# A decoder layer step: projection gate tiles moved into the decode attention, with earlier loads and packed sample rows

### What does this kernel compute?

```python
ada = jax.nn.silu(c) @ w_ada + b_ada
shift, scale, gate = jnp.split(ada, 3, axis=-1)
h = _rmsnorm(x, norm_g) * (1.0 + scale[:, None]) + shift[:, None]
q_a, kv_a, g_a, z_a, qkv_b, a_b, b_b, z_b, gm = jnp.split(h @ w_in, split_pts, axis=-1)
o_a = nsa(q_a, kv_a, g_a, caches) * jax.nn.silu(z_a)
o_b, conv_new, s_new = gdn(qkv_b, a_b, b_b)   # with its own norm
o_b = o_b * jax.nn.silu(z_b)
gm_a, gm_b = jnp.split(jax.nn.sigmoid(gm), 2, axis=-1)
m = gm_a * (o_a @ w_o_nsa) + gm_b * (o_b @ w_o_gdn)
y = _rmsnorm(x + gate[:, None] * (m @ w_out), final_g)
```

### What was edited?

- The two modulation tiles of the output gate (w_ada blocks 4 and 5) are computed inside the token product, after its eighth tile, in a PSUM bank not yet in use. The bias adds of the other four are placed between the feature scalings on VectorE, five of eight modulations go to ScalarE (before: four), and the sample columns to GpSimd.
- The 32 sample rows of the token product, and of the last product with w_out, are computed as four partial sums over two of the eight feature tiles each, in four 32-row strips of the PSUM bank, and added by one matmul with a constant matrix.
- The second group's selected keys have their own buffer, loaded during the prompt attention; its values go into the buffer of the first group's keys, and the window keys and values take the place of q.
- Block 10 of w_feat (two of the four z tiles of the GDN projection) is loaded at the end of the prompt attention and multiplied in the decode attention, in 48 matmuls of 352 columns spread over TensorE's stream. The GDN projection computes two z tiles instead of four.
- The scan's decode states are kept in the qkv buffer, cleared tile by tile. The first output weights load during the scan. The transposes of the GDN output stand between the matmuls of the second product.

```diff
 # stage_input
-                for n in range(6):
+                for n in range(4):
...
-                dve.wait_ge(rstd_ready, 1)
-                for k in range(KT):
-                    dve.tensor_tensor(hT[:, k, :], hT[:, k, :], rstd, ALU.mult).then_inc(scaled, 1)
...
-                for n in range(4):
-                    add_bias(n)
+                add_bias(0)
+                add_bias(1)
+                dve.wait_ge(rstd_ready, 1)
+                scale(range(0, 3))
+                add_bias(2)
+                scale(range(3, 5))
+                add_bias(3)
+                scale(range(5, 6))
                 dve.wait_ge(ada_t, 1)
...
+                scale(range(6, KT))
...
+                for k in range(ON_ACT, KT):
+                    dve.tensor_scalar(hT[:, k, 0:SEQ], hT[:, k, 0:SEQ], modA[:, k, 8:9], modB[:, k, 8:9], ALU.mult, ALU.add)
+            @block.gpsimd
+            def _(po):
+                po.wait_ge(mod_ready, 3)
+                for k in range(KT):
+                    hs = by_sample(k)
+                    po.wait_ge(scaled, k + 1)
+                    po.tensor_tensor(hs, hs, modA[:, k, 0:NB].unsqueeze(2).to_broadcast([P, NB, NT]), ALU.mult).then_inc(sample_step, 1)
 # stage_nsa_project
+                def sample_parts():
+                    for k in range(KT // NG):
+                        for h in range(2):
+                            for c in range(NG):
+                                mm = pe.matmul(featP[0][c * NS:(c + 1) * NS, h, 0:KVH], hT[:, c * (KT // NG) + k, SEQ:TOK], wt[h][:, c * (KT // NG) + k, :],
+                                               start=(k == 0), stop=(k == KT // NG - 1))
+                    mm.then_inc(part_prod, 1)
+                def sample_sum():
+                    pe.wait_ge(part_out, 1)
+                    for h in range(2):
+                        mm = pe.matmul(featP[1][0:NS, h, 0:KVH], T["sum4"][:], kvt[:, QT, h * KVH:(h + 1) * KVH])
+                    mm.then_inc(sum_prod, 1)
                 for n, (t, h) in enumerate(tiles):
-                    m = P if t < QT else NS
+                    if n == GATE_AT + 1:
+                        pe.wait_ge(ld_gate, 32)
+                        for i in range(2):
+                            for k in range(KT):
+                                for c in range(4):
+                                    mm = pe.matmul(gateP[32 * c:32 * c + 32, i, 0:P], T["cT"][:, k, :], w_gate[i][:, k, c * P:(c + 1) * P],
+                                                   start=(k == 0), stop=(k == KT - 1))
+                        mm.then_inc(gate_prod, 1)
+                    if n == EARLY:
+                        sample_parts()
+                    if n == EARLY + 2:
+                        sample_sum()
 # stage_sample_attention
+        kSG, vSG = (T["kS"], T["kN"]), (T["vS"], T["kS"])
...
+                steps = iter([(u, k) for u in range(6) for k in range(KT)])
+                def gate_steps(n):
+                    for u, k in itertools.islice(steps, n):
+                        if k == 0 and u:
+                            pe.wait_ge(z_read, u)
+                        mm = pe.matmul(zP[:, 0:TB], T["zw"][:, k, u // 3 * P:(u // 3 + 1) * P], T["hT"][:, k, u % 3 * TB:(u % 3 + 1) * TB],
+                                       start=(k == 0), stop=(k == KT - 1))
+                        if k == KT - 1:
+                            mm.then_inc(z_prod, 1)
+                pe.wait_ge(T["ld_zw"], 16)
+                gate_steps(KT)
...
+                    if G:
+                        gate_steps(2)
...
+                    if G:
+                        gate_steps(1)
...
+                    gate_steps(KT)
                     pe.wait_ge(e, 3 * G + 2)
...
+                    gate_steps(3)
                     pe.wait_ge(v, VG * G + 17)
...
+                    gate_steps(KT if G else 2)
                     pe.wait_ge(v, VG * G + 18)
+                gate_steps(6 * KT)
 # stage_prompt_attention
+                load_pages(sp, T, 1, 0, SG * NPAGE, T["kN"], T["in"]["sel_k"], T["ld_kn"])
...
+                sp.wait_ge(pt_ready, base[U - 2])
+                sp.dma_start(T["zw"], T["in"]["w_feat"][10].rearrange("p (k n) -> p k n", k=KT)).then_inc(T["ld_zw"], 16)
 # stage_gdn_project
-        NZ, NF = NJ, 12
-        blocks = list(range(4, 12))
+        NZ, NF = 2, 12
+        blocks = list(range(4, 10)) + [11]
...
+                    if f == 1:
+                        act.activation(zbT[:, 0:2, :], zbT[:, 0:2, :], ACT.Silu)
 # stage_gdn_scan
-        SS = sb("SS", [P, NJ, NB, P])
+        SS = T["qkv"][:, 0:NJ, 1:3, :].rearrange("p j c (b e) -> p j (c b) e", e=P)
...
+                sp.dma_start(T["w_first"][:], T["in"]["w_gm"][0].rearrange("p (k n) -> p k n", k=KT)[:, :, 0:P]).then_inc(T["ld_first"], 16)
 # stage_output
-                    product_features(pe, gP, wg[f % 2], hT, c).then_inc(g_prod, 1)
+                    product_features(pe, gP, wg[f % 2] if u else T["w_first"], hT, c, turn_output if u == 1 else None).then_inc(g_prod, 1)
...
+                        if t == QT - 2:
+                            for k in range(KT // NG):
+                                for c in range(2):
+                                    for i in range(NG):
+                                        mm = pe.matmul(turnP[i * NS:(i + 1) * NS, c, :], mT[:, i * (KT // NG) + k, SEQ:TOK], wf[:, i * (KT // NG) + k, c * 512:(c + 1) * 512],
+                                                       start=(k == 0), stop=(k == KT // NG - 1))
+                            mm.then_inc(part_prod, 1)
...
+                        if t == QT:
+                            pe.wait_ge(part_out, 2)
+                            for c in range(2):
+                                mm = pe.matmul(bank(t)[0:NS, c, :], T["sum4"][:], parts[:, c, :])
+                            mm.then_inc(y_prod, 1)
+                            break
```

More of the change, by code:

```diff
@@ L1 @@
 from contextlib import ExitStack
+import itertools
 import numpy as np
@@ L67, in stage_input @@
         inv_ready, rstd_ready, dve_step = sem("inv_ready"), sem("rstd_ready"), sem("dve_step")
-        scaled = sem("x_scaled")
-        hT, gate, ones, ident = T["hT"], T["gate"], T["ones"], T["ident"]
-        ada_rows = [ada[:, n, :] for n in range(4)] + [gate[:, n, :] for n in range(2)]
+        scaled, sample_step = sem("x_scaled"), sem("x_sample_step")
+        ON_ACT = 5
+        hT, ones, ident = T["hT"], T["ones"], T["ident"]
+        ada_rows = [ada[:, n, :] for n in range(4)]
         by_sample = lambda k: hT[:, k, SEQ:TOK].rearrange("p (b t) -> p b t", b=NB)
@@ L87, in _ @@
                 sp.dma_start(T["q_scale"][:], T["in"]["q_scale"]).then_inc(T["ld_pg"], 16)
[L88 to L91, removed]
+                sp.wait_ge(ld_b, 64)
             @block.scalar
@@ L104, in _ @@
                 act.wait_ge(mod_ready, 3)
-                for k in range(1, KT, 2):
+                for k in range(ON_ACT):
                     act.wait_ge(scaled, k + 1)
@@ L118, in _ @@
                 pe.wait_ge(silu_ready, 1)
-                for n in range(6):
[L120 to L126, removed]
+                for n in range(4):
+                    pe.wait_ge(ld_wa[n], 16)
                     if n >= 2:
@@ L130, in _ @@
                         for c in range(4):
-                            mm = pe.matmul(adaP[32 * c:32 * c + 32, n % 2, 0:P], cT[:, k, :], wa[n % 4][:, k, c * P:(c + 1) * P],
+                            mm = pe.matmul(adaP[32 * c:32 * c + 32, n % 2, 0:P], cT[:, k, :], wa[n][:, k, c * P:(c + 1) * P],
                                            start=(k == 0), stop=(k == KT - 1))
                     mm.then_inc(ada_prod, 1)
+                pe.wait_ge(ada_ready, 4)
+                pe.wait_ge(ld_b, 64)
+                for i in range(4):
+                    mm = pe.transpose(trP[:, i * P:(i + 1) * P], ada[:, i, :], ident[:])
+                mm.then_inc(ada_t, 1)
             @block.vector
@@ L149, in add_bias, with scale @@
                     dve.tensor_tensor(ada_rows[n], adaP[:, n % 2, 0:P], bada[:, n, :], ALU.add).then_inc(ada_ready, 1)
-                for n in range(4):
-                    add_bias(n)
+                def scale(ks):
+                    for k in ks:
+                        dve.tensor_tensor(hT[:, k, :], hT[:, k, :], rstd, ALU.mult).then_inc(scaled, 1)
+                add_bias(0)
[6 more added lines that the diff above has]
+                scale(range(5, 6))
                 dve.wait_ge(ada_t, 1)
@@ L210, in stage_nsa_project @@
         tok_prod, tok_out, ab_clear = sem("tok_prod"), sem("tok_out"), sem("ab_clear")
+        ld_gate, gate_prod, gate_rows = sem("ld_gate"), sem("ada_gate_prod"), sem("ada_gate_rows")
+        w_gate = [b[:].rearrange("p a k s n -> p (a k s n)").rearrange("p (k n) -> p k n", k=KT) for b in T["xc"]]
+        gateP = featP[1]
+        GATE_AT = 7
         kv_t, kv_copied = sem("kv_t"), sem("kv_copied")
@@ L215, in stage_nsa_project @@
```

(101 more changed lines are left out.)

104 lines of the change are left out of this document (64 added, 40 removed).

### What did one profiled run look like?

The page is one execution under the profiler, slowest core; times in us unless marked ns, Lnnn a source line. Parts: engine busy times, 40 slices in busy tenths (PEclk is TensorE's granted clock), DMA queues, the critical chain, the costliest instruction groups (busy, mean ns, idle before and its releaser), DMA issues. The chain is left out here.

```text
span 1691.0 us, 29914 instructions
## 1 busy us (share of the span) xinstructions
PE 1542.0 (91%) x12182; PEld 1029.7 (61%) x12182; DVE 576.6 (34%) x1400; ACT 413.9 (24%) x984; POOL 221.1 (13%) x330
## 2 busy tenths in 40 slices
PE   4899999899999647999996999987799999999997
PEld 3555667666776425666664787875466666665442
DVE  4210100267766432336712555535510110000333
ACT  3100011267666321122222544431200000000100
POOL 0000000155544230000002112113000000000000
PEclk8999999789999768999996999985799999999999
DMA  9302301312200241101301000000341111100121
GB/s 399 145 0 79 97 25 50 98 45 89 115 2 1 83 137 58 51 25 50 30 1 39 3 3 3 3 3 12 100 174 38 38 38 38 38 0 0 50 80 51
DMA packets 58266, 96.83 MB, mean 57 GB/s; under 512 B 17914, under 2 KB 46106, under 8 KB 53978
## 3 DMA queue, kind: packets, MB, share of 16 engines
q1 hardware_dynamic: 53322, 84.37, 15.0%
q10 hardware_dynamic: 3504, 6.42, 1.0%
q0 software_dynamic: 1312, 4.20, 0.7%
HBM read 86.58 MB, written 12.55 MB: 59 GB/s over the span
## 5 line engine op out<-in xcount | busy, mean ns | idle before, releaser
L180 PE MATMUL ogP<-hT,ow 128*128 128x352 f32 x768 | 232.4, 463 | 10.3 <-DMA oo<-in_w_o 10.3
L180 PE MATMUL gfP<-hT,gw 128*128 128x352 f32 x768 | 233.7, 462 | 5.8 <-DMA gw<-in_w_feat 5.8
L180 PEld LDWEIGHTS ogP<-hT,ow 128*128 128x128 f32 x768 | 147.2, 192 | 94.1 <-DMA oo<-in_w_o 11.8
L180 PEld LDWEIGHTS gfP<-hT,gw 128*128 128x128 f32 x768 | 144.7, 191 | 82.2 <-DMA gw<-in_w_feat 5.9
L902 POOL TENSOR_SCALAR ss<-ss,inv,gates 128x640 f32<-128x640 f32 (+7 forms) x128 | 99.4, 782 | 440.5 <-DVE inv L862 440.5
L180 PE MATMUL featP<-hT,w 128*128 128x352 f32 x384 | 115.5, 460 | 0.0
L242 PE MATMUL tokP<-cmp_place,hT 128*128 128x404 f32 (+1 forms) x288 | 98.0, 503 | 1.2 <-PEq L2108 1.2
L1960 ACT ACTIVATE sg<-ogP 128x1056 f32<-128x1056 f32 x16 | 16.8, 1051 | 327.2 <-PE ogP L180 327.2
L180 PEld LDWEIGHTS featP<-hT,w 128*128 128x128 f32 x384 | 72.2, 190 | 39.2 <-issue 0.7
L815 ACT ACTIVATE ss<-ss,low 128x640 f32<-128x640 f32 (+7 forms) x128 | 92.6, 725 | 7.7 <-DVE low L850 5.8
L772 PE MATMUL tP<-ident,ss 128*128 128x128 f32 (+6 forms) x592 | 85.1, 288 | 2.1 <-DVE ppT L718 2.1
(11 more groups left out here) (377 smaller groups left out, 2011.1 us busy)
## 6 DMA issues: line engine op xcount, KB each, us to landing
xc<-in_w_ada SPq DMA_DIRECT2D x4, 2048.0 KB, 20.8
gw<-in_w_feat SPq DMA_DIRECT2D x7, 1024.0 KB, 4.9
ow<-in_w_gm SPq DMA_DIRECT2D x7, 1024.0 KB, 5.0
xc<-in_cmp_pool SPq DMA_DIRECT2D x48, 128.0 KB, 2.1
hT<-in_xT SPq DMA_DIRECT2D x8, 528.0 KB, 6.6
w<-in_w_feat SPq DMA_DIRECT2D x4, 1024.0 KB, 4.9
qkv<-in_w_out SPq DMA_DIRECT2D x2, 2048.0 KB, 11.3
qkv<-in_x SPq DMA_DIRECT2D x8, 512.0 KB, 3.5
```

What stands on the lines that cost most here:

```text
L180: mm = pe.matmul(out[:, b, 0:TB], w[:, k, ft * P:(ft + 1) * P], x[:, k, b * TB:(b + 1) * TB], start=(k == 0), stop=(k == KT - 1))
```

### How long did it take before?

| what | value |
|---|---|
| median of 3 runs | 1694.95 us (1692.83 to 1696.75) |
| the profiled execution | 1692.61 us, span 1691.0 us |
| TensorE busy | 1542.0 us, 91% of the span |
| VectorE, ScalarE, GpSimd busy | 576.6, 413.9, 221.1 us |
| mean granted TensorE clock | 0.936 |
| TensorE busy in 60 to 110 us (token product) | 50.00 of 50 us, clock 1.00 |
| TensorE busy, 575 to 585 us (decode attention, group 0) | 7.18 of 10 us, clock 0.50 |
| TensorE busy, 585 to 595 us | 3.15 of 10 us, clock 0.67 |
| TensorE busy, 595 to 605 us | 6.96 of 10 us, clock 0.81 |
| TensorE busy, 605 to 615 us (group 1) | 0.68 of 10 us, clock 0.53 |
| TensorE busy, 625 to 635 us | 3.35 of 10 us, clock 0.50 |

### What did the forecast say?

TensorE, busy for 91% of the span, was taken as the bound. Savings of 9 + 3 + 5 + 26 + 7 + 4 = 54 us off 1695, with 3 us kept back, gave 1644 us; range 1630 to 1662.

### Did it help?

New time over old: 0.9677, so faster.

The median fell from 1694.08 us to 1641.65 us (four runs each): ratio 0.9677, 95% interval 0.9639 to 0.9715. The forecast was 1644. The profiled execution has a span of 1640.7 us, TensorE is busy for 93% of it, and the mean granted clock is 0.946 (0.936 before).

A forecast was written before the change was run, and what follows sets the result against it.

The forecast's parts named there:

- earlier start of the token product: Input stage: bias adds put between the scalings and gate tiles moved out start the product near 48, not 57.12: minus 9 us.
- token product: First projection: loses a ninth tile pair (10.9 us), gains 4 us of packed sample products and 3.9 of gate tiles: minus 3.
- decode stage: Decode attention: page waits of 9.46 and 5.29 us go, 48 added steps cost 35 us or more against 26 of gaps: about minus 5.
- GDN projection: GDN projection: loses half its gate products, 28.57 us, but its tail of copies and Silu becomes visible: minus 26 us.
- scan and wait for the first output weights: Before the output: first weights are resident, so 5 of the 10.28 us wait go.
- transposes woven into the output: Output: transposes woven into the product give 2 us more.
- last product and end: Output: last 32-row product of 13.92 us becomes 3.5 packed earlier plus a 1.7 sum, held up by VectorE's finishing: minus 4.
- The strongest way to a slower kernel: Decode attention: 48 steps at half clock, 57 us, plus delayed early pages, near 1700 us; chance of slower 0.01.

### Why was the prediction right, and where its terms were not?

**The main cause.** The kernel became faster mainly because 48 matmuls of TensorE moved from the GDN projection into waits of the decode attention, and because the pages of the second decode group load earlier. Of 50.3 us between the two profiled spans, 35.2 come from these two stages, and the runs split them. With the gate matmuls put back into the GDN projection and all else changed, the decode stage took 64.78 us instead of 80.26 before: 15.5 us come from the second group's keys in their own buffer and the loads that thereby start earlier, nearly all of it the two page waits of 9.46 and 5.29 us, which are gone. Moving the 48 matmuls then took 25.3 us off the GDN projection and added 5.5 to the decode stage: 19.8 us by the stages, 16.0 between the medians of the two kernels. That they stand in the waits is what pays: the same 48 matmuls behind the second group took the stage from 70.32 to 100.44 us and the kernel from 1641.65 to 1668.55. The early loading is as necessary: with the second group's keys loaded late and the matmuls in place the stage took 93.56 us, 13.3 more than before the change, and the kernel 1663.09. The other 15 us of the 50.3 are read from the stages; no run took those parts of the change back.

**The total was right, partly because errors cancel.** The forecast was 1644 us, the measured median 1641.65.

| term | forecast, us | measured, us |
|---|---|---|
| earlier start of the token product | -9 | -7.4 |
| token product | -3 | -0.7 |
| key compression, with feature product and prompt attention | 0 | +4.5 |
| decode stage | -5 | -9.9 |
| GDN projection | -26 | -25.3 |
| scan and wait for the first output weights | -5 | -3.2 |
| transposes woven into the output | -2 | -3.2 |
| last product and end | -4 | -5.1 |

**Decode stage: the price of the moved matmuls was wrong.** The prediction took the clock that the stage had before (0.50 to 0.81) for the 48 added matmuls, 35 us or more against some 26 us of gaps that they would fill: 9 us, less the 14.75 us of page waits. The pages gave 15.5 us and the matmuls cost 5.5. They were busy for 30.54 us. They filled less idle time than forecast, 15.8 us: TensorE was idle for 33.0 of 64.60 us in the run without them and for 17.2 of 70.20 us with them. The rest was paid by a term that the prediction did not have: the stage's own products shrank by 9.1 us, from 31.59, in the run without the moved matmuls, to 22.5, as the granted clock over the stage rose from 0.71 to 0.96 of 2.4 GHz (0.64 before the change). The prediction treated the clock as a property of the stage, while the added work changes it. That work alone does this was shown by 28 products with unread results in the same waits: clock 0.92, own products 25.3 us, decode stage 60.97 us instead of 64.78. The Trainium skill, "TensorE: Matmul & The Clock Gate", Part 1, says that "the default state is throttled, and activity releases the throttle"; the trace agrees, with 0.71 without these products and 0.92 with them. The strongest way to a slower kernel that the prediction named, all 48 matmuls at half clock (57 us), did not occur.

**Token product: the opposite error.** The removed pair of tiles and the added work were sized well: 2.92 us of packed sample products, 1.54 of sums, 3.70 of gate tiles, against 10.9 removed. What was missed is that taking the gate tiles out of the input stage leaves TensorE idle for 8.81 us before the product, where the wait had been 1.25. The product then starts at 1.2 GHz (0.50 from 49.7 to 52 us). With 14 products of unread results in that gap it started at full clock and took 95.45 us instead of 97.23. For packing, the Trainium skill, "TensorEngine Tiling (Array Packing)", section "Theoretical Speedup", gives up to four times where one dimension is at most 32; here 16 products in four strips took 2.92 us where two tiles at 98.04 / 18 us each took 10.9, 3.7 times. With the 1.54 us of sums it is 2.4 times.

**Start of the token product.** It came at 49.74, not near 48. The kernel with the gate matmuls put back and the one with the second group's keys loaded late, whose input stage is the same, started it at 48.45 and 48.46 us. There the last modulation tile ran in 1.96 us, at full clock; in the changed kernel it took 3.59 us at half clock (0.50 from 36.2 to 38 us). So 1.3 us are that tile's clock, which differed between executions of the same code. In all of them GpSimd's sample columns end last, here at 48.83 us, a microsecond after ScalarE.

**Key compression.** Not foreseen: 3.5 us more. TensorE waited 6.42 us for cache pages instead of 3.91, behind eight page loads that ScalarE issued in 10.10 us instead of 8.10, and the product behind the wait took 9.98 us instead of 8.50. The kernels derived from the changed one had this stage at 48.1 to 50.2 us, against 46.42 before, and these eight issues at 9.5 to 10.7 us, which speaks for the change as its cause, though the kernel before has one profile. Why ScalarE's issues became slower was not tried and stays open.

**GDN projection and output.** Half of the gate products, 28.57 us, left the GDN projection. The tail behind the last transposes (a copy of 0.59 us, a table load of 1.28, a Silu of 1.05) became visible as forecast, though the Silu had stood behind the last product before as well: the scan's first product follows an idle time of 9.33 us instead of 6.52, and 1.9 of these 2.8 us are the copy and the table load. At the output the wait fell from 10.28 to 5.16 us as forecast; the scan stage with this wait gave only 3.2 us, so the scan itself was 2 us longer. Its time differs by some 5 us between runs of the same scan code, so this is not put down to the change. In the output, 2.3 of the 3.2 us are the woven transposes. The rest of the 3.2, and 1.3 of the 5.1 us at the end, lie in the first product of each stage (16.10 and 15.67 us instead of 16.94 each), which the forecast did not count.

### What carries over to other kernels?

A matmul that stands on the chain elsewhere and needs nothing from a latency-bound stage can cost that stage far less than its own duration when it stands in the waits: 30.54 us of moved matmuls made the decode stage 5.5 us longer, because they filled 15.8 us of idle time and held the clock up for the stage's own products, which became 9.1 us shorter. Price moved work at the clock that the stage will have with it, not at the clock it had, and place each piece just before a wait that is about as long; the same work at the end of the stage cost the kernel 27 us here. Filling gaps does not hold the clock everywhere: in the changed kernel it was 0.50 from 576 to 578 us, behind a wait of 3.02 us that was left open. Taking work out of a wait has the opposite cost: ask which product comes first after the new gap, and add the microseconds that it will run at half clock, 1.8 us for the token product.

### What did the runs show of the hardware that was not expected?

Products whose results nothing reads made a stage shorter: 28 of them, 17.83 us of TensorE time, took the decode stage from 64.78 to 60.97 us (one profiled execution of each kernel). After 0.88 us of idle time the token product began at full clock (1.00 from 48 to 51 us in that run); after 4.09 us of idle time it began at 0.56, although 8 such products had kept the clock at 1.00 before. The clock also fell without a long idle time: with the 28 products in the decode stage it was 0.50 from 602 to 604 us, and no gap in the ten microseconds before 600.4 us was longer than 0.83 us. Weight loads of about 420 GB/s beside it did not slow the token product's matmuls: its first eight tiles took 43.65 us with them, 5.46 each, and four later ones 21.97, 5.49 each, where it started at full clock.
